# Second latent layer's output projection half inside its attention, two-chunk score slots, and four attention barriers dropped

### Which function is being tuned?

```
mod_s = modulation(c, w_mod[layer], b_mod[layer])       # six vectors: shift, scale, gate, twice
hs = adaln(xs, mod_s[0], mod_s[1])                       # rms_norm(x) * (1 + scale) + shift
# odd layer, latent: 16 heads of 64, 4 KV heads, window +-128 and 512 context keys
z = h @ w_in
q, k, v = split(z); q, k = rms_norm(q, k); rope
s = einsum(q, k) * 64 ** -0.5; mask |kpos - qpos| <= 128; softmax with a sink logit; @ v
xs = xs + mod_s[2] * (attn @ w_out)                      # w_out 1024 x 1024
xs = xs + mod_s[5] * conv_ffn(adaln(xs, mod_s[3], mod_s[4]), w_up, conv_w, conv_b, w_down)
# xc goes through the same with modulation(c_ctx)
```

### What does the change do?

- The barrier behind each attention is gone. The output projection waits for the attention units of its own row block (`ready`), and for the PSUM banks that the attention used (`after_att`). Its last input chunk is multiplied last; in the context layers the first four output chunks get their other seven input chunks (`wo1`) ahead of the last unit.
- In the latent odd layer every score slot holds two chunks, so that bank 4 is free. There `filler` runs the 8 modulation blocks in the first quarter of the slots, and then the output projection of row blocks 0 and 1, two matmuls at a time. Its weight has an SBUF buffer of its own, loaded during the attention; two of the four PT tiles move.
- The norm that opens the context odd layer has its squares and sums taken during the down projection before it; only the last step (`ph`) stays behind the barrier.
- The residual update of the output projection is an item of its own (`wox`). At the start, the fetch of input tiles 4 to 7 waits for one modulation block fewer.

```diff
--- before.py
+++ after.py
@@ -491,7 +493,8 @@
             o.add("begin", st=st)
             lds = coming
             ml1 = [o.load("mod", L=l, blk=b) for l, b in latent_mods(st)]
-            wout = [o.load("wout", st=st, cb=cb) for cb in range(2)]
+            inside = S and not st.even
+            wout = [dict(kind="wout", st=st, cb=cb, i=("own", cb), done=None) if inside else o.load("wout", st=st, cb=cb) for cb in range(2)]
             nsb = 2 if S else 1
             ffn = [{"u": [o.load("up", st=st, u=u) for u in range(FC // 2)], "d": [o.load("down", st=st, co=co) for co in range(KC)]} for _ in range(nsb)]
             coming = make_lds(follows) if follows else None
@@ -500,9 +503,8 @@
             if not st.even and S:
                 o.add("holds", st=st, ld=lds["hold"])
             if not S and L == 1:
-                o.add("head", st=st, dep=())
-                for _ in prep(st, 0, 8):
-                    pass
+                for c in range(KC):
+                    o.add("ph", c=c, **ahead_norm)
             o.add("bias", st=st, lds=lds, part=0, a=[o.tile("aux", 4, ("d_bias", (st.grp, st.L, i))) for i in range(2)])
             gate = None
             active = []
...
@@ -570,9 +572,8 @@
 
                 if p >= first_score + 2:
                     return []
-                if S and st.even:
-                    return banks_left(3 * (p % 2), 3 * (p % 2) + 3)
-                return banks_left(3 * (p % 2), 3 + 2 * (p % 2)) if S else banks_left(2 * (p % 2), 2 * (p % 2) + 2)
+                w = 3 if S and st.even else 2
+                return banks_left(w * (p % 2), w * (p % 2) + w)
...
@@ -655,13 +656,47 @@
                             u = dict(c=c, hf=hf, q0=rg * 512, pair=pair)
                             chs = chunks_windowed(rg)
                             todo += [dict(u=u, kbs=ch["kbs"], mask=ch["mask"], first=i == 0, last=i == len(chs) - 1) for i, ch in enumerate(chs)]
-                every = 2 * len(todo) // 5 // 2 // len(ml1)
                 gi, at = 0, 0
+                nslots = (len(todo) + 1) // 2
+                held = banks_left(4, 5)
+                later = []
+
+                def filler():
+
+                    nonlocal held
+                    gating = None
+                    while ml1:
+                        ld = ml1.pop(0)
+                        o.need(ld)
+                        n = o.num("mod")
+                        ld["done"] = ("p_mod", n)
+                        o.add("mod", n=n, L=ld["L"], blk=ld["blk"], ld=ld, bank=4, pf=held)
+                        held = [("d_mod", (n, 1))]
+                        if ld["blk"] == 5:
+                            gating = held
+                        yield
+                    for blk in range(2):
+                        for co in range(KC):
+                            n = o.num("wo")
+                            ready = [("d_f", (max(it["u"]["n"] for it in todo if it["u"]["q0"] == 512 * blk), "f"))]
+                            for part in range(4):
+                                o.add("wo", n=n, st=st, t0=blk * 512, co=co, ld=wout[co // 4], bank=4, mf=held, ready=ready,
+                                      kcs=range(2 * part, 2 * part + 2))
+                                if part == 3:
+                                    later.append(dict(n=n, st=st, t0=blk * 512, co=co, bank=4, mods=gating))
+                                    held = [("d_wo", n)]
+                                yield
+
+                turns = 8 + 2 * KC * 4
+                fill = filler()
+                started = 0
                 while at < len(todo):
-                    wide = o.count["score"] % 2 == 0
-                    tail = o.num("mod") if wide and ml1 and gi // 2 % every == every - 1 else None
-                    chunks = todo[at:at + (3 if wide and tail is None else 2)]
+                    tail = None
+                    chunks = todo[at:at + 2]
                     at += len(chunks)
+                    if gi == 6:
+                        for ld in wout:
+                            o.add("ld", ld=ld, after=[("d_qk", (st.last_qk, "fin"))])
                     for ch in chunks:
                         if ch["first"]:
                             ch["u"]["n"] = o.num("unit")
@@ -670,11 +705,18 @@
                     x, xf = o.tile("PT", 4, ("p_pv", g))
                     qn = o.made[(st.grp, st.L, False, chunks[-1]["u"]["c"], chunks[-1]["u"]["q0"] // 512)]
                     o.add("watt", st=st, g=g, p=p, pf=[*pf, *slot_left(p)], x=x, xf=xf, qn=qn, chunks=chunks)
-                    if tail is not None:
-                        ld = ml1.pop(0)
-                        o.need(ld)
-                        ld["done"] = ("p_mod", tail)
-                        o.add("mod", n=tail, L=ld["L"], blk=ld["blk"], ld=ld, bank=2, pf=())
+                    for late_wo in later:
+                        o.add("wox", **late_wo)
+                    later.clear()
+                    row_group = chunks[-1]["u"]["q0"] // 512
+                    quarter = nslots // 4
+                    if gi < quarter:
+                        want = 8 * gi // quarter
+                    else:
+                        want = 8 + max(0, min(64, 64 * (gi - quarter - 12) // (nslots - quarter - 24)))
+                    while started < want:
+                        next(fill, None)
+                        started += 1
                     pend.append(dict(g=g, x=x, chunks=chunks))
                     if len(pend) > lag or at >= len(todo):
                         for old in [pend.pop(0)] if at < len(todo) else pend:
@@ -713,12 +755,51 @@
                 while pend:
                     old = pend.pop(0)
                     finish(emit_pv(old), old["g"])
+            if inside:
+                for _ in fill:
+                    pass
+                for late_wo in later:
+                    o.add("wox", **late_wo)
             assert not ml1
             if S:
                 o.add("modfin", L=L, j0=32, n=None)
             if S and st.even:
                 o.add("modfin", L=1, j0=8, n=None)
-            o.add("bar", n=o.num("bar"))
+            st.last_unit = {}
+            if S and not st.even:
+                for it in todo:
+                    st.last_unit[it["u"]["q0"] // 512] = it["u"]["n"]
+            else:
+                for u in units:
+                    for blk in ((u["q0"] // 512,) if S else (0, 1)):
+                        st.last_unit[blk] = u["n"]
+            used = set()
+
+            def after_att(bk, old):
+
+                if bk in used:
+                    return list(old)
+                used.add(bk)
+                n = o.count["score"]
+                out = list(old)
+                size = 3 if S and st.even else None
+                for p in (n - 2, n - 1):
+                    lo, hi = (3 * (p % 2), 3 * (p % 2) + 3) if size else (2 * (p % 2), 2 * (p % 2) + 2)
+                    if lo <= bk < hi:
+                        out += o.free[("score", p)]
+                if inside and bk == 4:
+                    out += held
+                if S and not st.even:
+                    n = o.count["acc3"]
+                    for x in (n - 3, n - 2, n - 1):
+                        if bk == 5 + x % 3:
...
+                    n = o.count["acc"]
+                    for x in (n - 2, n - 1):
+                        if bk in ((6 + x % 2,) if S else (4 + 2 * (x % 2), 5 + 2 * (x % 2))):
+                            out += o.free[("acc", x)]
+                return out
 
             if S:
                 sblocks = [[(0, 1024, "zero", "halo")], [(1024, 2048, "saved", "zero")]]
...
@@ -755,26 +836,51 @@
                     off += b - a + 2
                 plans.append((pieces, windows))
 
-            for cb in range(2):
+            for cb in range(0 if inside else 2):
                 o.need(wout[cb])
             whole = {pc[0] // 512: pc for pc in plans[0][0] if pc[1] == 512}
             edge = [pc for pc in plans[0][0] if pc[1] != 512]
             active, behind = [], None
             while not S and o.count["bank3"] % 3 != 1:
                 o.tile("bank3", 3, *o.free[("bank3", o.count["bank3"] - 3)])
-            for blk in range(st.nblk):
+            if inside:
+                for blk in range(2):
+                    active.append(a2(st, 0, whole[blk], [("d_wo", o.count["wo"] - 9 + 8 * blk), ("d_f", (st.last_unit[3], "f"))], after_att))
+                whole = {}
+            for blk in range(2 if inside else 0, st.nblk):
                 base, sq = None, []
                 if blk in whole:
                     t, n, col, first, last = whole[blk]
                     q = o.num("a2")
                     st.norms.append((q, col, n))
                     a, af = o.tile("bank3", 3, ("d_a2", (q, "tm", 7)))
-                    base = dict(q=q, st=st, t=t, n=n, col=col, a=a, af=af, pre=first, post=last, follows=True)
```

(127 more changed lines are left out.)

### What did one profiled run look like?

One profiled execution on the slowest core, in us unless ns is written; L12 is line 12 of the kernel. 1 busy time (PEld: TensorE's weight loads), 2 busy tenths in 40 slices (PEclk: granted clock), 3 DMA queues, 4 the chain that ended last, 5 costly groups with the idle time before them and its releaser, 6 DMA issues.

```text
span 2926.8 us, 48193 instructions; the slowest of 8 cores (2916.9 to 2926.8 us)
## 1 busy us (share of the span) xinstructions
PE 2661.6 (91%) x15732; PEld 1447.3 (49%) x15732; DVE 1696.1 (58%) x2827; ACT 1683.6 (58%) x2255; POOL 820.0 (28%) x768
## 2 busy tenths in 40 slices
PE   3889999999999998888889999999977999868998
PEld 2443333356666664434444666676643444443444
DVE  4464222269738935757775894687245771465751
ACT  1568999756526614679983663564255540584430
POOL 2321000015514524343330442343100442101440
PEclk6999999999999999999999999999988999989999
DMA  9300643137695682032233568678716568142565
GB/s 163 73 1 8 94 58 44 17 35 81 62 92 61 72 87 32 1 44 30 30 44 41 63 72 85 95 125 94 106 39 72 64 72 93 41 57 29 73 67 100
DMA packets 347081, 184.10 MB, mean 63 GB/s; under 512 B 144132, under 2 KB 341716, under 8 KB 346838
## 3 DMA queue, kind: packets, MB, share of 16 engines
q0 software_dynamic: 324640, 151.40, 46.1%
q1 hardware_dynamic: 22198, 29.61, 3.0%
HBM read 316.65 MB, written 15.73 MB: 114 GB/s over the span
## 4 chain that ended last, share of the span: by engine, by line
PE 70%; ACT 13%; DVE 7%; issue 6%; DMA 2%; POOL 2%; SPq 1%; ACTq 0%; DVEq 0%; POOLq 0%
PE psall L1201 42%; PE psall L1478 14%; ACT PT L1583 6%; PE psall L1298 4%; ACT PT L1590 4%; PE psall L1409 2%; PE psall L1428 2%; PE psall L1310 1%; PE psall L1371 1%; DMA ring<-w_down 1%; POOL tF L2108 1%; PE psall L1389 1%; PE psall L1446 1%; ACT tF L1540 1%; PE psall L1261 1%
## 5 line engine op out<-in xcount | busy, mean ns | idle before, releaser
L1201 PE MATMUL psall<-h,ring 128*128 128x343 bf16 (+2 forms) x5632 | 929.3, 327 | 12.1 <-ACT h L1626 12.1
L1201 PEld LDWEIGHTS psall<-h,ring 128*128 128x128 bf16 x5632 | 548.6, 97 | 387.4 <-issue 18.6
L1634 ACT ACTIVATE zt<-psall,cwT 128x341 f32<-128x341 f32 (+2 forms) x616 | 441.1, 716 | 414.1 <-PE psall L1201 287.1
L2131 POOL TENSOR_TENSOR actT<-zt,zt 128x341 bf16<-128x341 f32 (+2 forms) x308 | 344.8, 1119 | 575.3 <-ACT zt L1641 476.3
L1478 PE MATMUL psall<-actT,ring 128*128 128x341 bf16 (+2 forms) x2816 | 467.7, 327 | 3.6 <-DMA ring<-w_down 3.6
L2002 DVE SCALAR_TENSOR_TENSOR zt<-psall,cwT,zt 128x341 f32<-128x341 f32 (+2 forms) x616 | 411.7, 668 | 84.4 <-ACT zt L1634 82.7
L2004 DVE SCALAR_TENSOR_TENSOR zt<-psall,cwT,zt 128x341 f32<-128x341 f32 (+2 forms) x616 | 415.8, 675 | 66.8 <-DVE zt L2002 3.7
L1583 ACT ACTIVATE PT<-psall,negB 128x1536 bf16<-128x1536 f32 (+1 forms) x272 | 362.0, 1423 | 29.8 <-PE psall L1409 27.6
L1478 PEld LDWEIGHTS psall<-actT,ring 128*128 128x128 bf16 x2816 | 274.9, 98 | 192.8 <-issue 7.0
L2008 DVE SCALAR_TENSOR_TENSOR xT<-psall,modT,xT 128x342 f32<-128x342 f32 (+1 forms) x128 | 78.8, 617 | 342.4 <-PE psall L1478 342.2
L1590 ACT ACTIVATE PT<-psall,negB 128x1024 bf16<-128x1024 f32 (+1 forms) x183 | 229.0, 1302 | 25.9 <-PE psall L1371 19.5
(11 more groups left out here) (218 smaller groups left out, 2900.8 us busy)
## 6 DMA issues: line engine op xcount, KB each, us to landing
ring<-w_up POOLq DMA_DIRECT2D x132, 512.0 KB, 9.7
ring<-w_down POOLq DMA_DIRECT2D x48, 704.0 KB, 10.9
ring<-w_mod POOLq DMA_DIRECT2D x24, 1024.0 KB, 10.9
ys<-xst SPq DMA_DIRECT2D x16, 512.0 KB, 2.8
ring<-w_in_even POOLq DMA_DIRECT2D x6, 1024.0 KB, 13.2
ring<-w_in_odd POOLq DMA_DIRECT2D x6, 1024.0 KB, 10.3
xst<-xs SPq DMA_DIRECT2D x8, 512.0 KB, 10.2
QA<-xs SPq DMA_DIRECT2D x8, 512.0 KB, 5.5
```

Source lines behind the costliest of these rows:

```text
L1201: last = mm(out, lhsT=l, rhs=r, start=(i == 0), stop=(i == len(pairs) - 1))
L1634: ac(out=zt(st, s["x"])[:, 0:ln], in_=bank5(s["m"])[:, 1:1 + ln] if st.S else pair(s["m"]), func=AF.Identity, bias=cwT[:, st.L, 3, jc:jc + ...
L2131: g.tensor_tensor(out=b["actT"][:, s["j"], s["at"]:s["at"] + ln], in0=zt(s["st"], s["xa"])[:, 0:ln], in1=zt(s["st"], s["x"])[:, 0:ln], op= ...
```

### How long did it take before?

| | |
|---|---|
| median of 3 runs | 2932.58 us (2931.83 to 3093.53) |
| the profiled execution, own time | 2928.28 us |
| its span, slowest core | 2926.8 us (cores 2916.9 to 2926.8) |
| TensorE busy | 2661.6 us, 91% |
| VectorE, ScalarE, GpSimd busy | 1696.1, 1683.6, 820.0 us |
| chain that ended last | PE 70%, ACT 13%, DVE 7%, issue 6% |
| output projection's matmuls (768 of 128x512) | busy 184.3 us, idle before them 20.1 us |
| latent odd attention | about 1285 to 1540 us |
| attention of the context odd layer | ends at 2636 us |

### Faster or slower?

New time over old: 1.0046, so close to no change.

The changed kernel takes 2942.66 us (median) against 2931.44 for the kernel before on the same chip: the ratio is 1.0046, interval 1.0025 to 1.0068. It was forecast to be 1.7% faster, and it is about half a per cent slower. Some executions of either kernel run at a lower granted clock on one die and take some per cent longer; ratios and intervals here leave them out.

What follows compares the result with a forecast made beforehand. ScalarE, busy 227 of the second latent attention's 255 us, was taken to set its pace, with TensorE busy 214. Gains of 28 + 13 + 9 + 1 = 51 us (1.7%) gave 2882 us, range 2858 to 2910.

Steps and rivals of the forecast that it cites:

- What the attention paid: Latent odd attention: expected to grow by some 15 us with half the output projection moved in, the move netting about 13.
- 40 us of gaps: Second latent attention: TensorE, busy 214 of 255 us, has about 40 us of gaps for the moved projection groups.
- 13 us to 224 exponentials instead of 182: Latent odd attention: by busy time 224 x 1.108 = 248 us against 235.4 before, 13 us more.
- What the stretch behind gave back: Behind the latent odd attention: 16 projection groups of 1.73 us move inside, so 28 us leave this stretch.
- The barriers: Ends of the four attentions: most of TensorE's standstill (20 us) and slow clock behind it (8 us) goes, 28 us.
- The norm ahead of the context odd layer: Between down projection and first projection matmul: of 15.7 us, hT writes (4.7 us) and few waits stay, about 9 go.
- The start: Kernel start: the earlier fetch of input tiles gives 1 us.
- The rival: Latent odd attention: projection pieces and mod blocks delay scores, 0.3 us per slot, 67 us, ending at 2948; no separate chance.
- the forecast's gains: Whole kernel: 28 us from barriers, 13 from the move, 9 from the norm, 1 from the start; 51 us.

### Why was the prediction wrong?

**The main cause.** The kernel became slower because moving half the output projection into the latent odd attention costs more than it returns. The attention grew from 254.0 to 290.2 us and the stretch behind it shrank from 70.1 to 55.5. With that move alone undone, and everything else kept as changed, the kernel took 2910.64 us, 0.67% less than before (interval 0.50 to 0.85%), with an attention of 254.5 us and 63.8 us behind it. The move thus cost 35.7 us inside and gave 8.3 us behind, 27.4 us net in the mean of the cores. The kernel times, of the slowest core, lie 33 us apart (0.46% above and 0.67% below); the rest was not followed.

**What the attention paid, forecast 15 us, measured 36.** The forecast counted work (43 more exponentials, 28 us more matmuls into 40 us of gaps) and no dependency. Two dependencies were missing from it, and both stand in the diff.

- VectorE's residual update empties the single bank in which the moved groups are summed. It queues behind a pair's normalisation, TensorE waited 14.1 us for it, in 8 waits, and since TensorE's queue holds scores and values behind that wait, ScalarE stood idle as well. With the same matmuls dealt out in four slots of nine, so that five slots lie between two groups, these waits disappeared and the attention took 274.5 us: 15.7 us.
- 2 MB of projection weights were loaded in the midst of the modulation blocks. The DMA engines moved 161 GB/s at full share, the fourth block came 11 us late, and over 20 us, from within this wait on, the granted clock was 0.74. With the projection's weights loaded behind the blocks, the wait was 0.2 us and the first 49 exponentials took 11 us less. The attention took 282.2 us, 8.0 us less, since the later load cost 3 us in its own place. All eight blocks in the first quarter of the slots were not the trouble: with the projection left outside they still stand there, and the attention took 254.5 us.
- Both edits together gave 268.6 us, and 14.6 us stayed above the attention of before. Against the run with the projection left outside, 6.0 us of that lie around the later load: TensorE waited 2.40 us for GpSimd, which was busy issuing eight loads ahead of a mask multiply, and up to 3.0 us for the weights, of which this run waits for both halves. The other 8.5 us are spread over the 128 slots in which nearly all the pieces run, at a granted clock of 1.00 (TensorE busy 18.5 to 19.5 us in each of five windows of 20 us there). That part is what TensorE's added 28 us of work cost without a wait of its own; that it is the work itself is argued from these rows, as no run separated it from the shared bank.

**What was not the cause.** The forecast charged 13 us to 224 exponentials instead of 182, by busy time. With 224 two-chunk exponentials and no projection between them the attention took 254.5 us against 254.0. Busy times of single instructions overlap (1541 ns for 1536 columns and 1112 for 1024), so their sum is no length of a stretch. Where exponentials follow at once they start 1439 ns apart with three chunks and about 1010 ns with two, 480 and 505 ns a chunk; for the 246 chunks that changed form this makes 6 us. Even these did not show, since the two-chunk exponentials of before had slack: most of them were followed 1206 ns after their start and not 1010, waiting for scores.

**What the stretch behind gave back, forecast 28 us for the move, measured 8.** The forecast subtracted the 16 moved groups as if TensorE set the length. With all 32 groups there, it does (busy 60.95 of 64 us with the projection left outside): the groups of the projection hide the norms of the row blocks. After the change the norms of row blocks 0 and 1, which used to hide under groups that are now gone, follow one another under only 16 groups. In the diff they also wait for the last unit of the attention, `("d_f", (st.last_unit[3], "f"))`, though row block 0 had its last residual update 100 us before the last exponential (at 1462.9 and 1563.6 us); whether they could run earlier was not tried. In the timeline after, groups of the projection alternate with waits for a norm's squares:

```profile
1590.41 1.13 ACT L1754 ACTIVATE fB<-xT 128x512 bf16<-128x512 f32 x2
1591.17 0.58 PE L1586 MATMUL psall<-fB,ones 128*128 128x512 bf16 x1 [4.50 <-ACT fB L1754]
1591.55 3.62 PE L1576 MATMUL psall<-QA,wout 128*128 128x512 bf16 x8
```

The three lines also show the clock: behind the gap eight matmuls took 3.62 us instead of 1.89, at a granted clock of 0.50, the level of 1.2 GHz. The Trainium skill, "TensorE: Matmul & The Clock Gate", section "Wait — 56ns, not 53.3ns?", gives 426.7 ns from start to start for 512 columns at 1.2 GHz and 215.7 ns at 2.4 GHz; the trace agrees, 0.43 us a matmul behind the gap and 0.216 in the steady part. When six of eight matmuls of each group behind the attention were left out, some 21 us of TensorE's work, the stretch fell only from 56.4 to 45.0 us, with TensorE busy for 18.63 of 44 us. The wait for the last unit (5.6 us) and the two norms one behind the other (18.2 and 17.3 us) take 41 of these 45 us, so as long as they start there, a move out of this stretch's 63.8 us could not give back its full 28 us.

**The barriers, forecast 28 us for four, measured about 12.** In the latent even layer 5.6 us went, in the odd one 6.3 (70.1 to 63.8 with the projection left outside), near the 7 us apiece of the forecast (no run put a barrier back alone). In the two context layers nothing went: 40.4 us before and after, and 40.1 against 40.9. TensorE did start earlier, but there is little to start from:

```profile
2224.79 2.37 DVE L2092 TENSOR_TENSOR QA<-psall,rl 64x1024 bf16<-64x1024 f32 x2
2226.16 9.05 PE L1576 MATMUL psall<-QA,ring 128*128 128x512 bf16 x31 [3.13 <-DVE QA L2092]
2234.88 2.07 DVE L2098 SCALAR_TENSOR_TENSOR xT<-psall,modT,xT 128x512 f32<-128x512 f32 x3 [7.73 <-PE psall L1576]
...
2236.50 0.38 PE L1586 MATMUL psall<-fB,ones 128*128 128x512 bf16 x1 [1.29 <-ACT fB L1754]
```

VectorE normalises the last two units back to back (2.37 us for both), so the seven-chunk pieces, which want the last but one, start about one product ahead of whole groups. And since four groups are done in parts, the first residual update comes 8.7 us behind the first matmul; in the profile before it came 3.7 us behind it. Counted from the last exponential, it comes after 13.7 us instead of 11.1, and after 9.7 us without the pieces. The norm that hangs on it starts later, and TensorE then waits. The first 31 matmuls took 9.05 us, where 31 at 0.216 would take 6.7: the granted clock was 0.67 over the first 6.9 us, so the slow clock behind the gap stayed. Without these pieces the two stretches took 39.3 and 40.6 us: the pieces cost up to a microsecond.

**The norm ahead of the context odd layer, forecast 9 us, measured 6.2**, of which the down projection ahead, now with squares in it, took up to 2.2 back. The mechanism held; its size was too high, and the terms in it were others. The forecast took 2507.04 us for the first projection matmul, but in TensorE's timeline before the change the first ran at 2502.44 us, and the 4.7 us of writes to hT already had matmuls under them. It let those writes stay and counted nothing for 88 small matmuls, 80 on the shift vector and 8 beside them, which before ran from 2498.60 us on, beside the rescaling. Now they stand on the chain behind the barrier: 2.31 us of issue and 4.00 us of these matmuls. What follows the down projection now, in the chain of waits:

```profile
2490.59 9.50 PE psall L1618 x44
2500.60 1.28 ACT L1667
2503.16 2.31 issue
2505.47 4.00 PE psall L1337 x88
```

**The start, forecast 1 us, measured 6.4.** TensorE's wait for input tile 4 fell from 8.82 us to 1.84 us in the timelines, because its load no longer queues behind one more modulation block's matmuls. This term was too small, and was not worked out from any row.

**The rival.** The forecast's rival to the other side had the right place (the moved pieces and the modulation blocks delay the scores), but spread evenly, 0.3 us on each of 224 slots, 67 us in all, where 36 us were measured, most of it in a few waits. That its 2948 us lies near the measured 2942.66 is luck: it took the forecast's gains for granted, and they came in at about half. A forecast of 15 us for the most intricate part of the change, with both engines above 84% busy, deserved a wider range.

### What carries over to other kernels?

Work moved into the gaps of an engine with one in-order queue brings its buffer's release and its loads with it: find who empties the bank, what stands ahead of that in the emptier's queue, and how many bytes must land by then, since one such wait stops both busy engines. Before counting a moved piece as saved behind, ask what it used to hide there: the length left is that of the next chain, here a wait and two norms, 45 us. When instructions change size, take their pace from start to start, not their busy time, and look for slack in front of them.

### What did the runs show of the hardware?

Exponentials of 1536 and of 1024 columns that follow at once start 1439 and about 1010 ns apart, though one of each lasts 1541 and 1112 ns: each overlaps the next by 0.1 us. Loads of 1 MB in packets of about 1 KB moved 145 to 161 GB/s on a core over stretches of 20 us, with the DMA engines' share at 1.00 to 1.12. The median time from issue to landing of the kernel's 24 blocks of w_mod rose from 10.9 to 17.0 us when 2 MB of other weights were issued in the midst of eight of them; with these weights behind the eight it was 11.2 us, though the blocks lay as close together. Eight loads issued in a row kept GpSimd for 5 us (0.65 to 0.72 us each), and the mask multiply behind them came late.
